# Narrow products in the triangular inverse of a gated delta rule

## The edit

The products stream only the columns that a level can change: the left product those of T's even blocks of width w, the updates the even blocks of X and the odd blocks of U, 64 columns of 128 each. The left product now uses the unmasked akk as weights. The level mask, transposed, is multiplied into the product while VectorE copies it from PSUM; ScalarE no longer copies X. GpSimd writes the zeros of X's other half. One VectorE operation subtracts both updates. The triangular masks of the scores go into the exponent of the decay. The identities are written by ScalarE.

```diff
@@ TensorE, before the scores of the chunks
+                for n in range(4):
+                    tr = pe.transpose(ps[:, 7, cs(n)], gc[:, 2 + n, :], ident[:, :])
+                tr.then_inc(lev_done, 1)
...
+                pe.wait_ge(lev_copied, 1)
+                for n in range(4, LEVELS):
+                    tr = pe.transpose(ps[:, 7, cs(n - 4)], gc[:, 2 + n, :], ident[:, :])
+                tr.then_inc(lev_done, 1)
@@ helpers
+        def halves(t, w, odd):
+            return t.rearrange("p (b q) -> p b q", q=2 * w)[:, :, odd * w:odd * w + w]
@@ TensorE, the inverse
-                    b = 4 + 2 * (n % 2)
-                            pe.matmul(ps[:, b, cs(h)], Um[:, c, h, :], Xm[:, c, h, :], start=True, stop=True)
-                        mm = pe.matmul(ps[:, b + 1, cs(h)], Xm[:, c, h, :], Um[:, c, h, :], start=True, stop=True)
...
-                    pe.wait_ge(am_done, n + 1)
-                        mm = pe.matmul(ps[:, 2 + n % 2, cs(h)], AM[:, c, h, :], Tm[:, c, h, :], start=True, stop=True)
+                def half_product(n):
+                    c, w = n % NCH, 1 << n // NCH
...
+                        mm = pe.matmul(ps[:, 2 + n % 2, 64 * h:64 * h + 64].rearrange("p (b q) -> p b q", q=w),
+                                       akk[:, c, h, :], halves(Tm[:, c, h, :], w, 0), start=True, stop=True)
+                def update(n):
+                    c, w, b = n % NCH, 1 << n // NCH, 4 + n % 2
+                    pe.wait_ge(xs_done, n + 1)
+                    pe.wait_ge(xz_done, n + 1)
...
+                            pe.matmul(ps[:, b, 64 * h:64 * h + 64].rearrange("p (b q) -> p b q", q=w),
+                                      Um[:, c, h, :], halves(Xm[:, c, h, :], w, 0), start=True, stop=True)
...
+                        mm = pe.matmul(ps[:, b, 256 + 64 * h:320 + 64 * h].rearrange("p (b q) -> p b q", q=w),
+                                       Xm[:, c, h, :], halves(Um[:, c, h, :], w, 1), start=True, stop=True)
@@ GpSimd
+                for n in range(NCH * LEVELS):
+                    c, w = n % NCH, 1 << n // NCH
+                    if n >= NCH:
+                        pool.wait_ge(dtu_done, n - NCH + 1)
+                    pool.memset(halves(Xm[:, c].rearrange("p h n -> p (h n)"), w, 1), 0.0).then_inc(xz_done, 1)
@@ ScalarE
-                    act.activation(Xm[:, n % NCH].rearrange("p h n -> p (h n)"), ps[:, 2 + n % 2, :], ACT.Copy)\
-                       .then_inc(xs_done, 1)
+                act.wait_ge(kq_done, NCH)
+                for t in (Tm, Um):
+                    act.activation(t.rearrange("p c h n -> p (c h) n"),
+                                   ident[:, :].unsqueeze(1).to_broadcast([P, NCH * GH, P]), ACT.Copy).then_inc(eye_done, 1)
@@ VectorE, the scores of a chunk
-                        ins = dve.tensor_scalar(stage[:, c % 2, cs(h)], Gb[:, h, cs(c)], gcol[:, c, h:h + 1], 0.0,
-                                                ALU.subtract, ALU.min)
+                        ins = dve.scalar_tensor_tensor(out=stage[:, c % 2, cs(h)], in0=Gb[:, h, cs(c)],
+                                                       scalar=gcol[:, c, h:h + 1], in1=not_past,
+                                                       op0=ALU.subtract, op1=ALU.min)
...
-                    dve.tensor_tensor(aqk[:, c], aqk[:, c], mask[0], ALU.mult)
-                    link(dve.tensor_tensor(akk[:, c], akk[:, c], mask[1], ALU.mult))
@@ VectorE, the inverse
-                    dve.tensor_tensor(AM[:, c], akk[:, c], lev, ALU.mult).then_inc(am_done, 1)
+                def masked(n):
...
+                    lev = halves(gc[:, 2 + n // NCH, :], w, 0).unsqueeze(1).to_broadcast([P, GH, P // (2 * w), w])
+                    dve.tensor_tensor(Xm[:, c].rearrange("p h (b q) -> p h b q", q=2 * w)[:, :, :, 0:w],
+                                      ps[:, 2 + n % 2, 0:256].rearrange("p (h b q) -> p h b q", h=GH, q=w), lev,
+                                      ALU.mult).then_inc(xs_done, 1)
...
-                        dve.tensor_tensor(Tm[:, c], Tm[:, c], heads(ps[:, b, :]), ALU.subtract)
-                    dve.tensor_tensor(Um[:, c], Um[:, c], heads(ps[:, b + 1, :]), ALU.subtract).then_inc(tu_done, 1)
+                        part = tu_part(c, w)
+                        dve.tensor_tensor(part, part, ps[:, b, :].rearrange("p (t b q) -> p t b q", t=2, q=w),
+                                          ALU.subtract).then_inc(tu_done, 1)
```

More of the change, by code:

```diff
@@ L165, in build @@
         Gb, Bb = at("Gb", 0, [P, GH, SEQ]), at("Bb", 8192, [P, GH, SEQ])
-        Tm, Um = at("Tm", 0, [P, NCH, GH, P]), at("Um", 8192, [P, NCH, GH, P])
         qkv = at("qkv", 16384, [P, 12, SEQ])
         o_t = at("o_t", 16384, [P, GH, SEQ])
-        Xm = at("Xm", 24576, [P, NCH, GH, P])
+        TU = at("TU", 16384, [P, (3 * NCH - 1) * GH * P + P])
+        Tm, Um = (TU[:, 2048 * n:2048 * n + 2048].rearrange("p (c h n) -> p c h n", c=NCH, h=GH) for n in range(2))
+        Xm = at("Xm", 32768, [P, NCH, GH, P])
         vnew = at("vnew", 24576, [P, 2, GH, P])
-        AM = at("AM", 32768, [P, NCH, GH, P])
         gsil = at("gsil", 40960, [P, GH, SEQ])
@@ L270, in build @@
         dmin_done, dec_done = sem("dmin_done"), sem("dec_done")
-        am_done, x_done, xs_done, dtu_done, tu_done = (
-            sem("am_done"), sem("x_done"), sem("xs_done"), sem("dtu_done"), sem("tu_done"))
+        x_done, xs_done, xz_done, dtu_done, tu_done = (
+            sem("x_done"), sem("xs_done"), sem("xz_done"), sem("dtu_done"), sem("tu_done"))
+        lev_done, lev_copied, eye_done = sem("lev_done"), sem("lev_copied"), sem("eye_done")
         uw_done, u_copied, w_copied = sem("uw_done"), sem("u_copied"), sem("w_copied")
@@ L444, in sb_source, with tu_part @@
             return t_w[U0["sb"] + 3 * (i // 2) + i % 2][:, 0:8 * P]
+        def halves(t, w, odd):
+            return t.rearrange("p (b q) -> p b q", q=2 * w)[:, :, odd * w:odd * w + w]
+        def tu_part(c, w):
+            r = 2048 + w
+            both = TU[:, SEQ * c:SEQ * c + 2 * r].rearrange("p (t r) -> p t r", r=r)[:, :, 0:SEQ]
+            return both.rearrange("p t (b q) -> p t b q", q=2 * w)[:, :, :, 0:w]
         block = ctx.enter_context(nc.Block())
@@ L728, in delta_rule @@
                     mm.then_inc(kq_done, 1)
[L731 to L735, removed]
-                    b = 4 + 2 * (n % 2)
-                    if n < NCH * (LEVELS - 1):
-                        for h in range(GH):
-                            pe.matmul(ps[:, b, cs(h)], Um[:, c, h, :], Xm[:, c, h, :], start=True, stop=True)
-                    for h in range(GH):
-                        mm = pe.matmul(ps[:, b + 1, cs(h)], Xm[:, c, h, :], Um[:, c, h, :], start=True, stop=True)
-                    mm.then_inc(dtu_done, 1)
-                for n in range(NCH * LEVELS):
-                    c = n % NCH
-                    pe.wait_ge(am_done, n + 1)
+                def half_product(n):
+                    c, w = n % NCH, 1 << n // NCH
                     if n >= NCH:
@@ L751, in delta_rule @@
                     for h in range(GH):
-                        mm = pe.matmul(ps[:, 2 + n % 2, cs(h)], AM[:, c, h, :], Tm[:, c, h, :], start=True, stop=True)
+                        mm = pe.matmul(ps[:, 2 + n % 2, 64 * h:64 * h + 64].rearrange("p (b q) -> p b q", q=w),
+                                       akk[:, c, h, :], halves(Tm[:, c, h, :], w, 0), start=True, stop=True)
                     mm.then_inc(x_done, 1)
+                def update(n):
+                    c, w, b = n % NCH, 1 << n // NCH, 4 + n % 2
+                    pe.wait_ge(xs_done, n + 1)
+                    pe.wait_ge(xz_done, n + 1)
+                    if n >= 2:
+                        pe.wait_ge(tu_done, n - 1)
+                    if n < NCH * (LEVELS - 1):
+                        for h in range(GH):
+                            pe.matmul(ps[:, b, 64 * h:64 * h + 64].rearrange("p (b q) -> p b q", q=w),
+                                      Um[:, c, h, :], halves(Xm[:, c, h, :], w, 0), start=True, stop=True)
+                    for h in range(GH):
+                        mm = pe.matmul(ps[:, b, 256 + 64 * h:320 + 64 * h].rearrange("p (b q) -> p b q", q=w),
+                                       Xm[:, c, h, :], halves(Um[:, c, h, :], w, 1), start=True, stop=True)
+                    mm.then_inc(dtu_done, 1)
+                pe.wait_ge(eye_done, 2)
+                pe.wait_ge(akk_done, NCH)
+                for n in range(NCH * LEVELS):
+                    half_product(n)
                     if n:
@@ L1215, in delta_rule @@
             def delta_rule():
+                pool.wait_ge(tok_done, NCH)
+                for n in range(NCH * LEVELS):
+                    c, w = n % NCH, 1 << n // NCH
+                    if n >= NCH:
+                        pool.wait_ge(dtu_done, n - NCH + 1)
+                    pool.memset(halves(Xm[:, c].rearrange("p h n -> p (h n)"), w, 1), 0.0).then_inc(xz_done, 1)
```

(36 more changed lines are left out.)

## The computation

```python
o = gated_delta_rule(l2_normalize(q) * 128 ** -0.5, l2_normalize(k), v, g, beta)
# per chunk and head, G = cumulative sum of g:
#   A[i, j] = beta[i] * (k[i] . k[j]) * exp(G[i] - G[j])  for j < i, else 0
#   T = inverse(I + A);  U = transpose(T)
#   U is then applied to beta * v and to beta * exp(G) * k
```

## Baseline

| what | value |
|---|---|
| median of 3 runs | 2495.14 us (2493.62 to 2495.15) |
| profiled execution, its span | 2488.9 us, 2486.8 us |
| busy: TensorE, VectorE, ScalarE, GpSimd | 93%, 40%, 32%, 39% of the span |
| left product of the inverse, first and last start | 211.2 us, 284.0 us |
| granted clock, 190 to 210 us (TensorE busy 8.56 of 20) | 0.75 |
| granted clock, 210 to 230 us (TensorE busy 18.81 of 20) | 0.83 |
| granted clock, 230 to 290 us (TensorE busy 19.81 to 20.00 of 20) | 1.00 |
| VectorE busy in 230 to 250, 250 to 270, 270 to 290 us | 13.65, 14.45, 12.32 us |

### Profiler output for the unedited kernel

How to read it: one execution, slowest core, us unless ns; L and a number is a source line. 1 busy time by engine, 2 the same in 40 slices (tenths; PEclk the granted TensorE clock), 3 DMA queues, 4 the chain that set the end, 5 groups by cost and what they waited for, 6 DMA issues and landing times. The chain is left out here.

```text
span 2486.8 us, 30436 instructions
## 1 busy us (share of the span) xinstructions
PE 2324.5 (93%) x11198; PEld 1802.1 (72%) x11198; DVE 982.6 (40%) x1403; ACT 799.4 (32%) x1226; POOL 968.1 (39%) x477
## 2 busy tenths in 40 slices
PE   6877979899998899899888999999999999999999
PEld 3647857778875678687666778887777447788887
DVE  3837524332213563666345233333036443333300
ACT  3331136322223222232314332222256443323211
POOL 3410035455442553364231445554334002455543
PEclk9978989999999999999998999999999889999999
DMA  2310011123222333443373232332221002223322
GB/s 93 97 34 1 1 54 43 60 92 99 92 89 61 122 95 114 126 138 99 128 225 140 86 97 93 98 99 94 90 91 53 18 1 59 85 93 101 102 93 92
DMA packets 69504, 214.37 MB, mean 86 GB/s; under 512 B 15536, under 2 KB 22576, under 8 KB 67376
## 3 DMA queue, kind: packets, MB, share of 16 engines
q1 hardware_dynamic: 60768, 197.30, 25.0%
q10 hardware_dynamic: 8656, 15.98, 1.8%
HBM read 196.21 MB, written 18.87 MB: 86 GB/s over the span
## 5 line engine op out<-in xcount | busy, mean ns | idle before, releaser
L1156 POOL TENSOR_TENSOR w_lo<-w_raw,w_hi 128x1024 fp32r<-128x1024 f32 (+2 forms) x299 | 766.0, 2563 | 1114.1 <-ACT w_hi L1310 1114.1
L603 PE MATMUL ps<-h_hi,w_hi 128*128 128x512 f32 x1536 | 619.8, 404 | 72.0 <-POOL w_lo L1156 35.7
L1310 ACT ACTIVATE w_hi<-w_raw 128x1024 fp32r<-128x1024 f32 (+2 forms) x299 | 329.8, 1104 | 983.2 <-PE ps L603 924.1
L603 PE MATMUL ps<-h_lo,w_hi 128*128 128x512 f32 x1536 | 605.7, 394 | 0.0
L603 PE MATMUL ps<-h_hi,w_lo 128*128 128x512 f32 x1536 | 605.7, 394 | 0.0
L603 PEld LDWEIGHTS ps<-h_hi,w_hi 128*128 128x128 f32 x1536 | 293.6, 191 | 159.9 <-issue 56.5
L603 PEld LDWEIGHTS ps<-h_lo,w_hi 128*128 128x128 f32 x1536 | 293.7, 191 | 63.6 <-issue 4.3
L603 PEld LDWEIGHTS ps<-h_hi,w_lo 128*128 128x128 f32 x1536 | 293.0, 191 | 62.5
L603 PE MATMUL ps<-e_hi,w_hi 128*128 128x512 f32 x352 | 140.6, 399 | 1.6 <-POOL w_lo L1156 1.6
L603 PE MATMUL ps<-e_hi,w_lo 128*128 128x512 f32 x352 | 140.4, 399 | 0.0
L603 PE MATMUL ps<-e_lo,w_hi 128*128 128x512 f32 x352 | 138.8, 394 | 0.0
(11 more groups left out here) (412 smaller groups left out, 3345.4 us busy)
## 6 DMA issues: line engine op xcount, KB each, us to landing
w_raw<-in_w SPq DMA_DIRECT2D x267, 512.0 KB, 3.5
w_raw<-in_w SPq DMA_DIRECT2D x32, 704.0 KB, 4.1
w_raw<-in_w SPq DMA_DIRECT2D x12, 768.0 KB, 4.3
scratch_l<-stage ACTq DMA_DIRECT2D x16, 256.0 KB, 2.3
scratch_c<-p_buf ACTq DMA_DIRECT2D x8, 512.0 KB, 2.6
l_all<-scratch_l SPq DMA_DIRECT2D x4, 1024.0 KB, 6.3
c_pow<-scratch_c SPq DMA_DIRECT2D x4, 1024.0 KB, 7.8
toep<-scratch_t SPq DMA_DIRECT2D x4, 1024.0 KB, 9.3
```

The lines of the kernel that those rows point to most:

```text
L603: mm = pe.matmul(out, w[:, slot, w0 + k, 0:m], o[:, k0 + k, :], start=first and k == 0 and n == 0, stop=last and k == k_n - 1 and n == 2)
L1156: pool.tensor_tensor(w_lo[:, slot, 0:k_n, :], w_raw[:, slot, 0:k_n, :], w_hi[:, slot, 0:k_n, :], ALU.subtract).then_inc(lo_done, 1)
L1310: act.activation(w_hi[:, slot, 0:k_n, :], w_raw[:, slot, 0:k_n, :], ACT.Copy).then_inc(hi_done, 1)
```

## Timing with the edit

The kernel now needs 2.4% more time.

The kernel of the change takes 2552.66 us (median of 4 runs, 2551.33 to 2557.11) against 2494.40 us before; the ratio is 1.0237, 95% interval 1.0219 to 1.0254. The forecast was 2459 us.

What follows compares the result with a forecast made beforehand. The prediction took TensorE as the limit in the inverse, with later stages waiting for it. Its terms, −33 − 6 + 2 = −37 us, led to 2459 us, range 2448 to 2474.

Steps and rivals of the forecast that it cites:

- TensorE is the limit where the change acts: In the inverse, TensorE limits before and after: a step falls from 2.68 to 1.47 us, VectorE's work stays below that.
- A pass falls from 112 to 61 ns: In the inverse, 64 streamed columns cut each pass to 61 ns; the stretch falls from 72.8 to 40 us, saving 33.
- The thin products may let the clock fall to its lower level: In the inverse, thinner products lower the clock: 122 ns a pass, stretch 79 us, about 2497 us; chance of slower 0.03.
- The inverse starts about 4 us earlier: Ahead of the inverse, less VectorE work saves 6 us; mask transposes, ScalarE copies and a VectorE operation add about 2.

## Review

### Why the prediction was wrong

**The main cause.** The kernel got 58 us slower because the whole inverse ran at TensorE's lower clock. The change made every product of it stream 64 columns (thin) instead of 128 (wide). The granted clock had fallen from 1.00 to 0.50 while TensorE waited 5.05 us just ahead of the inverse, and for 136.5 us these products never raised it, though TensorE had no gap; before, the clock had fallen in the same wait, and products of 128 columns raised it some 5 us after the inverse began. A pass took 213.5 instead of 112 ns, the inverse 136.5 instead of 74.7 us. With all thin products kept and only a burst of 24 wide products put into that wait, so that the clock did not fall and they began at 1.00, the inverse took 71.4 us and the kernel 2485.2 us, against 2552.7 us without the burst.

**The sum.** The forecast gained 37 us and the kernel lost 58, a miss of 95 us. 33 us of it were a gain that a thin pass never gives, 62 us are the lower clock, and a start of the inverse 4 us earlier than forecast takes a little off; some 5 us are not accounted for. The forecast's own terms give 2458 us where it says 2459, which changes nothing.

**"TensorE is the limit where the change acts."** Right. In the slow version it is busy for 20.00 us of every 20 with VectorE at 4.45, and it stays without a gap at the upper clock too: 30.00 us of 30 with VectorE at 12.8, when the burst kept the clock up.

**"A pass falls from 112 to 61 ns", worth 33 us: the step that failed in size, and to nothing.** At the upper clock a pass of 64 columns takes 111 ns, the same as one of 128. It did so with only the left product thin, and with all products thin behind the burst. What sets it is the load of 128 weight columns: at the lower clock a group of eight passes took 1.05 instead of 1.71 us with 64 weight columns, while streaming 32 instead of 64 columns past 128 weight columns took it only to 1.66 us. The Trainium skill, page "TensorE: Matmul & The Clock Gate", section "LDWEIGHTS (loading the stationary operand)", puts a load at its columns divided by 1.2 ns, whatever the rows: an estimate of 107 ns for 128 columns by that page. The traces agree with the dependence on columns, and show 111 ns a pass at the upper and 213.5 ns at the lower clock, so the estimate fits the upper one only. I had taken 61 ns from a group of 256 passes with 16 streamed columns. Its weights are 64 rows high, and in the code its passes alternate between rows 0 to 63 and rows 64 to 127 of the array; if the two halves overlap, that figure is a rate of two at once and no price of one. No experiment tested this, but two groups elsewhere in the trace of the kernel before speak for it:

```profile
1298.98 1.07 PE L983 MATMUL ps<-toep,u_b 128*64 128x128 f32 x8
1299.98 0.67 PE L989 MATMUL ps<-c_pow,xp 64*64 64x128 f32 x16
1300.58 1.07 PE L983 MATMUL ps<-toep,u_b 128*64 128x128 f32 x8
```

Both stream 128 columns past 64 weight columns, and both alternate between two halves of the columns of the array. With weights of 128 rows a pass takes 1.00/8 us = 125 ns, with weights of 64 rows that alternate between the two halves 0.60/16 us = 37.5 ns. So weights of 64 rows are no price list for weights of 128, and the row's shape, 64*128 beside 128*128, was there to be read.

**"The thin products may let the clock fall to its lower level", priced at 2497 us with a chance of a few in a hundred: right in kind, wrong in mechanism and price, and the step that turned the gain into a loss.** The thin products did not make the clock fall. It fell in the wait ahead of them, as in the kernel before, and the sum assumed that any unbroken work would bring it up again. Once up, thin products hold it: with levels 0 to 2 wide and levels 3 to 6 thin it stayed at 1.00 to the end. The price was wrong because I doubled the imagined 61 ns to 122, where at the lower clock a pass takes 213.5 instead of the real 111: 79 us forecast from the first to the last left product, and 335.7 − 202.8 = 132.9 measured. The Trainium skill, page "TensorE: Matmul & The Clock Gate", section "Part 1: The HAM clock gate", has activity release the clock. In the trace after the change unbroken thin passes did not release it for 136.5 us and wide ones did in about 5, so here the measurement decides.

**"The inverse starts about 4 us earlier" (6 us saved, 2 us added): right, and too small.** The first left product starts 8.4 us earlier, at 202.8 instead of 211.2 us (201.8 with all products wide). This is what is left as a gain when the clock is right: ratio 0.9968 (0.9954 to 0.9982) with all products wide, 0.9964 (0.9946 to 0.9982) with thin products behind the burst. The thin products themselves add nothing that these runs can separate.

**What stays open.** Why thin products can keep the clock but not raise it is seen, not explained. One thin product of three did not hinder the rise; where the border lies between that and three of three was not tried. Nor was it shown why the attention of the second block ran 12 us longer after the change than before; it ran 7 us longer with all products wide and with the burst too.

### What to carry to other kernels

Before narrowing what a product streams, find a row of a pass with the same weight shape, rows and columns, and fewer streamed columns: if the weight load already sets the pass (here 128 columns of fp32 weights, 111 ns at the upper clock, with 64 or 128 streamed), narrower products buy nothing. Then look at the granted clock at the moment the stage begins: a stage that starts low and relies on its own dense products to raise it can lose that by becoming thinner, and the loss (here 62 us) is far above what the thinning could save. Look for a wait just ahead of it in which the clock falls. Filling that wait with products whose result nobody uses is cheap (here the inverse began 2.7 us later), and a good experiment.

### What the runs showed of the hardware that was not expected

- The granted clock fell from 1.00 to 0.50 within a wait of TensorE of 5.05 us; with the wait filled it stayed at 1.00.
- The granted clock depended on how the stage began. The same 16 thin steps ran at 0.50 with thin steps ahead of them, and at 1.00 with 12 wide steps ahead of them, 5.12 against 2.68 us a step.
- TensorE can be busy without a gap for 136.5 us at 0.50 and not be granted more.
- An fp32 pass costs 111 ns at 1.00 and 213.5 ns at 0.50 with 128 weight columns, whether it streams 64 or 128 columns.
- Groups of different weight shape may cost more than their loads: with one group of 64 and two of 128 weight columns the step was 4.65 us, 0.35 us above the 4.3 us expected from the loads alone. Why was not tested.
